# A decoder layer on eight cores: the order of the first shared weight tiles, and where weight tiles are cast from DRAM to DRAM

### Which function is being tuned?

```python
def swiglu(x, w_gate, w_up, w_down):
    return (jax.nn.silu(x @ w_gate) * (x @ w_up)) @ w_down

def reference(x, ...):                      # x (8, 4096, 1024) float32, D_FF = 2816, one layer
    h = rms_norm(x, ffn1_norm_g[l])
    x = x + 0.5 * swiglu(h, ffn1_w_gate[l], ffn1_w_up[l], ffn1_w_down[l])
    h = rms_norm(x, mix_norm_g[l])
    proj = h @ w_in[l]                      # 1024 x 2328
    z_a, q, k_c, v_c, k_s, v_s, k_w, v_w, g = jnp.split(proj, SPLIT_OFFSETS, axis=-1)
    y_a = gmlp_mixer(jax.nn.gelu(z_a), ...) # gating inside 128-position chunks
    y_b = nsa_mixer(q, k_c, v_c, k_s, v_s, k_w, v_w, g, ...)
                                            # compressed, top-16 selected and window branches, 8 heads x 64
    x = x + jnp.concatenate([y_a, y_b], axis=-1) @ w_out[l]
    h = rms_norm(x, ffn2_norm_g[l])
    x = x + 0.5 * swiglu(h, ffn2_w_gate[l], ffn2_w_up[l], ffn2_w_down[l])
    return rms_norm(x, final_norm_g[l])
```

### What was edited?

In the stretch of shared tiles block 0 and block 1 now take each tile directly one after the other, where block 0 was one tile ahead. The squares of block 1 stand behind tiles 1 to 4 in pairs, and their sum, root and scaling, and the work on the bias tables, move with that. SyncE asks for block 1's x when block 0's x has landed, where it waited for the sixth weight tile. Of the second feed-forward's tiles, those with odd numbers are cast from DRAM to DRAM at two of three weight uses of feed-forward 4, where it was one of two; those with even numbers, which were stored from SBUF in feed-forward 3, are now cast from DRAM to DRAM in feed-forward 6. In the last block two kinds of small copies (the mask rows into QS, and the transposed output yT) move from VectorE to ScalarE.

```diff
--- before.py
+++ after.py
@@ -177,7 +177,7 @@
 ).split()
 NW = 10
 DMAS = (
-    ["cg", "csp", "cpl", "xend", "copy0", "copy1", "fst", "tabld", "selm", "wtv", "wtr", "ptv", "ptr", "wtvst", "wtrst"]
+    ["cg", "csp", "cpl", "xend", "copy0", "copy1", "copy2", "fst", "tabld", "selm", "wtv", "wtr", "ptv", "ptr", "wtvst", "wtrst"]
     + ["xld%d" % k for k in (1, 2)]
     + ["xin%d" % k for k in range(4)]
     + ["xlp%d" % k for k in range(3)]
@@ -336,19 +336,19 @@
 def first_groups():
 
     alone = [(0, f) for f in range(EARLY)]
-    both = [(0, EARLY)] + [t for f in range(EARLY, NF - 1) for t in ((0, f + 1), (2, f))] + [(2, NF - 1)]
+    both = [(n, f) for f in range(EARLY, NF) for n in (0, 2)]
     G = first_tiles(tile_groups(alone + both))
+    for f in range(1, 5):
+        G[8 * f + 7][1].extend(square(4, 2 * f - 2) + square(4, 2 * f - 1))
+    G[8 * 4 + 7][1].extend(total(4))
+    G[8 * 5 + 3][1].extend(root(4))
     for k in range(8):
-        G[8 * 3 + 7 + 3 * k][1].extend(square(4, k))
-    G[8 * 6 + 5][1].extend(total(4))
-    G[8 * 6 + 7][1].extend(root(4))
-    for k in range(8):
-        G[8 * 7 + 4 + 2 * k][1].append(("hn", 4, k))
-    G[100][1].append(("wst",))
-    G[108][1].append(("tab",))
+        G[8 * 5 + 7 + 2 * k][1].append(("hn", 4, k))
+    G[64][1].append(("wst",))
+    G[72][1].append(("tab",))
     for i in range(6):
-        G[136 + 16 * i][1].append(("tabl", i))
-    G[256][1].extend([("tabs",), ("qf", 0)])
+        G[104 + 16 * i][1].append(("tabl", i))
+    G[224][1].extend([("tabs",), ("qf", 0)])
     return G
 
 
@@ -641,7 +641,12 @@
 
     if w[0] in ("gate", "up") and w[1] == 0:
         return w[2] < EARLY
-    return w[0] in ("gate", "up", "dn") and w[1] == 1 and w[2] % 2 == 1
+    return w[0] in ("gate", "up", "dn") and w[1] == 1
+
+
+def copy_group(w):
+
+    return 0 if w[1] == 0 else 1 if w[2] % 2 else 2
 
 
 def casts(w):
@@ -675,10 +680,11 @@
 _early = [(kind, 0, f) for f in range(EARLY) for kind in ("gate", "up")]
 for _i, _w in enumerate(_early):
     COPY_AT["gate", 0, EARLY + 1 + _i] = _w
-_later = [weight_of(u) for u in USES if u[1] == 1 and u[0] in ("gate", "up", "dn") and copied(weight_of(u))]
-_beside = [u for u in USES if u[1] == 4 and u[0] in ("gate", "up", "dn")]
-for _i, _w in enumerate(_later):
-    COPY_AT[_beside[2 * _i]] = _w
+for _group, _n in ((1, 4), (2, 6)):
+    _later = [weight_of(u) for u in USES if u[1] == 1 and u[0] in ("gate", "up", "dn") and copy_group(weight_of(u)) == _group]
+    _beside = [u for u in USES if u[1] == _n and u[0] in ("gate", "up", "dn")]
+    for _i, _w in enumerate(_later):
+        COPY_AT[_beside[_i + _i // 2]] = _w
 assert all(w in COPY_AT.values() for w in CAST if copied(w))
 
 
@@ -1305,15 +1311,11 @@
             act.activation(out=PT[t % 6][:, :], in_=psb[bank_of["sc", t]][:, :], func=AF.Exp, scale=0.125).then_inc(*S["ex"].up(t))
 
         def qm(c, g):
-            if c >= 28:
-                return
             sr = slice(64 * (1 - g), 64 * (1 - g) + 64)
             q.wait_ge(*S["nst"].at(c, g))
             act.copy(out=QS[sr, g, c % 4, :, :], in_=psb[bank_of["nst", c, g]][sr, 0:128].unsqueeze(1).to_broadcast([64, 4, 128])).then_inc(*S["qm"].up(c, g))
 
         def yc(c):
-            if c >= 28:
-                return
             ci = c % 4
             q.wait_ge(*S["ytr"].at(c))
             act.copy(out=yT[:, 4:8, 128 * ci:128 * ci + 128],
@@ -1632,21 +1634,6 @@
                 q.wait_ge(*S["ytr"].at(c - 1))
             v.tensor_tensor(out=ybb[:, 256 * g:256 * g + 256], in0=y_of(g), in1=stp[:].rearrange("p h d -> p (h d)"), op=ALU.add).then_inc(*S["yb2"].up(c, g))
 
-        def qm(c, g):
-            if c < 28:
-                return
-            sr = slice(64 * (1 - g), 64 * (1 - g) + 64)
-            q.wait_ge(*S["nst"].at(c, g))
-            v.tensor_copy(out=QS[sr, g, c % 4, :, :], in_=psb[bank_of["nst", c, g]][sr, 0:128].unsqueeze(1).to_broadcast([64, 4, 128])).then_inc(*S["qm"].up(c, g))
-
-        def yc(c):
-            if c < 28:
-                return
-            ci = c % 4
-            q.wait_ge(*S["ytr"].at(c))
-            v.tensor_copy(out=yT[:, 4:8, 128 * ci:128 * ci + 128],
-                          in_=psb[bank_of["ytr", c]][:, :].rearrange("p (a q) -> p a q", a=4)).then_inc(*S["yc"].up(c))
-
         def oa(b, d):
             x = xb[b % 3]
             q.wait_ge(*S["om"].at(b, d))
@@ -1656,7 +1643,7 @@
         walk(dict(wst=wst, tabs=tabs, qf=qf, kce=kce, add=add, hn=hn, t=t_step, act=act_step, dr=dr_step, qk=qk, vw=vw, vn=vn, gadd=gadd, hg=hg, kc32=kc32_step, kct=kct,
                   vc=vc, lmax=lmax, lrec=lrec, imp0=lambda c, g: imp(c, g, 0), imp1=lambda c, g: imp(c, g, 1), imp2=lambda c, g: imp(c, g, 2),
                   imp3=lambda c, g: imp(c, g, 3), max1=max1, mrep=mrep, max2=max2, ns=ns, coef=coef, yb0=yb0, wrec=wrec, wcoef=wcoef, wtmp=wtmp, yb1=yb1,
-                  srec=srec, scoef=scoef, stmp=stmp, yb2=yb2, qm=qm, yc=yc, oa=oa))
+                  srec=srec, scoef=scoef, stmp=stmp, yb2=yb2, oa=oa))
 
 
     def gpsimd_program(q):
@@ -1732,7 +1719,7 @@
                 if u[1]:
                     q.wait_ge(*used(USES[i - NW]))
                 w = COPY_AT[u]
-                p.dma_start(out=tile_in(w, scr), in_=tile_in(w, dr)).then_inc(*S["copy%d" % w[1]].dma(w))
+                p.dma_start(out=tile_in(w, scr), in_=tile_in(w, dr)).then_inc(*S["copy%d" % copy_group(w)].dma(w))
             if u not in BY_CAST:
                 continue
             if i == 2:
@@ -1776,7 +1763,8 @@
             for k in range(4):
                 sp.dma_start(out=xb[0][:, k, :], in_=dr["xT"][128 * k:128 * k + 128, 0:TB]).then_inc(*S["xin%d" % (k // 2)].dma(k))
             norm_vectors()
-            q.wait_ge(*landed(USES[5]))
+            for k in range(4):
+                q.wait_ge(*S["xin%d" % k].all())
             load_x(1)
             const("rbt", rbx[0:32, :], dr["rbt"])
             const("oh", ohs, dr["c_oh"])
@@ -1823,7 +1811,7 @@
             if u in BY_CAST:
                 continue
             if copied(weight_of(u)):
-                q.wait_ge(*S["copy%d" % (u[1] % 2)].all())
+                q.wait_ge(*S["copy%d" % copy_group(weight_of(u))].all())
             else:
                 i0 = USE_INDEX[STORED_AT[weight_of(u)]]
                 q.wait_ge(*S["Wst%d" % (i0 % NW)].at(i0))
```

### Where does the old version spend its time?

One profiled execution on the slowest core, in us unless ns is written; L12 is line 12 of the kernel. 1 busy time (PEld: TensorE's weight loads), 2 busy tenths in 40 slices (PEclk: granted clock), 3 DMA queues, 4 the chain that ended last, 5 costly groups with the idle time before them and its releaser, 6 DMA issues.

```text
span 3002.7 us, 58207 instructions; the slowest of 8 cores (2953.6 to 3002.7 us)
## 1 busy us (share of the span) xinstructions
PE 2891.9 (96%) x18982; PEld 1412.8 (47%) x18982; DVE 1387.6 (46%) x2966; ACT 1519.5 (51%) x2784; POOL 295.3 (10%) x531
## 2 busy tenths in 40 slices
PE   6999899998999999999999999999999999999998
PEld 2444444454444544455444554445544555445543
DVE  3333563544535554554645436454364543543253
ACT  2115451443425652366525765267752688569831
POOL 4321322212120000001000010000100000000000
PEclk8889999999999999999999999999999999999999
DMA  8978989978794454534453345532445323431254
GB/s 161 177 137 166 189 165 160 177 169 204 185 212 136 119 169 143 160 96 149 130 185 113 88 146 160 160 99 82 140 159 164 95 80 105 147 95 55 68 168 129
DMA packets 219211, 423.53 MB, mean 141 GB/s; under 512 B 28803, under 2 KB 49667, under 8 KB 217324
## 3 DMA queue, kind: packets, MB, share of 16 engines
q1 hardware_dynamic: 159468, 286.86, 32.6%
q0 software_dynamic: 56432, 130.71, 22.5%
q10 hardware_dynamic: 3024, 2.25, 0.4%
HBM read 447.56 MB, written 60.36 MB: 169 GB/s over the span
## 4 chain that ended last, share of the span: by engine, by line
PE 85%; DMA 7%; DVE 3%; issue 2%; ACT 1%; POOL 1%; DVEq 0%; SPq 0%; ACTq 0%; POOLq 0%
PE psb L918 19%; PE psb L942 19%; PE psb L929 19%; PE psb L1073 10%; PE psb L1099 6%; PE psb L1125 3%; PE psb L956 2%; PE psb L1075 2%; DMA W<-wu 2%; PE psb L972 2%; PE psb L980 1%; DMA W<-wo 1%; DVE rstd L1411 1%; DMA W<-wfm 1%; DVE QS L1467 1%
## 5 line engine op out<-in xcount | busy, mean ns | idle before, releaser
L1305 ACT ACTIVATE PT<-psb 128x512 bf16<-128x512 f32 x1452 | 822.0, 599 | 395.0 <-PE psb L1073 300.9
L918 PE MATMUL psb<-hF,W 128*128 128x512 bf16 x2640 | 713.5, 383 | 6.9 <-DVE actT L1448 2.3
L929 PE MATMUL psb<-hF,W 128*128 128x512 bf16 x2640 | 712.7, 384 | 7.5 <-DMA W<-wu 5.9
L942 PE MATMUL psb<-actT,W 128*128 128x512 bf16 x2640 | 661.7, 384 | 4.1 <-DMA W<-scr_wd 2.1
L1432 DVE SCALAR_TENSOR_TENSOR th<-th,psb 128x512 f32<-128x512 f32 x352 | 241.8, 687 | 605.4 <-ACT th L1207 604.9
L1207 ACT ACTIVATE th<-psb 128x512 f32<-128x512 f32 x352 | 210.0, 597 | 584.0 <-PE psb L918 574.1
L1073 PE MATMUL psb<-QS,KS 128*128 128x512 bf16 x1056 | 395.9, 379 | 0.9 <-ACT PT L1305 0.6
L1099 PEld LDWEIGHTS psb<-Vs,PT 128*128 128x128 bf16 x4224 | 264.4, 98 | 235.2 <-issue 8.3
L929 PEld LDWEIGHTS psb<-hF,W 128*128 128x128 bf16 x2640 | 243.6, 98 | 252.1 <-issue 37.6
L942 PEld LDWEIGHTS psb<-actT,W 128*128 128x128 bf16 x2640 | 241.5, 99 | 245.1 <-issue 35.4
L918 PEld LDWEIGHTS psb<-hF,W 128*128 128x128 bf16 x2640 | 240.4, 98 | 240.0 <-issue 33.5
(11 more groups left out here) (196 smaller groups left out, 2591.7 us busy)
## 6 DMA issues: line engine op xcount, KB each, us to landing
W<-scr_wg SPq DMA_DIRECT2D x282, 256.0 KB, 2.8
W<-scr_wu SPq DMA_DIRECT2D x282, 256.0 KB, 2.9
W<-scr_wd SPq DMA_DIRECT2D x200, 256.0 KB, 3.0
W<-scr_wd SPq DMA_DIRECT2D x100, 192.0 KB, 2.7
W<-scr_wfm SPq DMA_DIRECT2D x72, 256.0 KB, 5.4
W<-wd POOLq DMA_DIRECT2D x56, 256.0 KB, 7.4
W<-scr_w SPq DMA_DIRECT2D x56, 256.0 KB, 5.6
outT<-xb POOLq DMA_DIRECT2D x56, 256.0 KB, 3.9
```

The lines of the kernel that those rows point to most:

```text
L918: mm = pe.matmul(psb[bank_of["gate", n, f]][:, :], lhsT=wt[:, k, :], rhs=norm_source(ni)[:, k, :], start=k == 0, stop=k == 7)
L929: mm = pe.matmul(psb[bank_of["up", n, f]][:, :], lhsT=wt[:, k, :], rhs=norm_source(ni)[:, k, :], start=k == 0, stop=k == 7)
L942: mm = pe.matmul(psb[bank_of["dn", n, d]][:, :], lhsT=wt[:, f - 8 * s, :], rhs=acts(n, f), start=f == 0, stop=f == NF - 1)
L1305: act.activation(out=PT[t % 6][:, :], in_=psb[bank_of["sc", t]][:, :], func=AF.Exp, scale=0.125).then_inc(*S["ex"].up(t))
```

### How long did it take before?

| | |
|---|---|
| median of three runs | 2986.54 us (2980.67 to 3147.83) |
| profiled execution | 3004.33 us, span of its slowest core 3002.7 us |
| spans of the cores in it | 2953.6 us (core 2) to 3002.7 us (core 6) |
| TensorE (PE) busy | 2891.9 us, 96% |
| ScalarE (ACT) busy | 1519.5 us, 51% |
| VectorE (DVE) busy | 1387.6 us, 46% |
| GpSimd (POOL) busy | 295.3 us, 10% |
| share of the chain that ended last | PE 85%, DMA 7%, DVE 3% |
| granted TensorE clock | 0.979 on core 6, 0.993 on core 2 |

### Faster or slower?

Change in run time: -0.23%.

The changed kernel took 2976.79 us (median; 2986.54 us before). The ratio of the times is 0.9977, with a 95% interval of 0.9969 to 0.9986: a gain of 0.2%, some 7 us by the ratio and 10 us by the medians. In some executions of both kernels the cores of one die, or of both, show a lower granted clock and the time is up to 17% longer; ratios, traces and pairs of cores are compared without these.

A forecast was written before the change was run, and what follows sets the result against it. TensorE, busy 96% of the span, was taken to bound the kernel. 2986.5 - 5 - 4 + 2 + 1 = 2980.5, lowered to 2978 us as repeated times might lie lower; range 2955 to 2995, within 2%: 0.96.

The forecast's parts named there:

- 5 us won in the opening: Opening: earlier x of block 1 removes most of TensorE's wait for its squares' sum, 4 to 10 us; weights later; 5 left.
- 4 us won in block 1's second feed-forward: In 750 to 900 us, even tiles' stores leave and odd copies end earlier: 4 of 8.4 us idle come back.
- 2 us lost beside block 2's attention: In about 950 to 1250 us, 34 new copies run at DMA share 0.48: 2 us lost by late weight tiles.
- 1 us lost in the last: Last attention: twelve copies move to ScalarE, 7 us more work there; its exponentials come later at times, 1 us lost.
- the prediction's way to the other side: ScalarE blocks on x in tile 1, weights starve, dense copies delay tiles beside both attentions: 20 us in all, 3006 us.

### Why the total was right and its parts were not

The prediction was 2978 us. Its terms, 5 us won in the opening, 4 us won in block 1's second feed-forward, 2 us lost beside block 2's attention and 1 us lost in the last, give 2980.5 us; the last 2.5 us were taken off because repeated times might lie lower. Measured were 2976.8 us. On the cores that set the time, the terms came out as 3 us won, 13 us won, nothing lost and 2 us won, and 11 us were lost beside block 1's attention, where the sum had no term. That the total fits is luck: errors of +9 and -11 us nearly cancel.

- The main cause of the measured time: GpSimd's queue now issues the casts of block 1's output weights before TensorE needs them, which won 13 us in one stretch, and the denser copies that make this possible cost 11 us in the stretch before it. Together these are 2.5 us; 3 us came in the opening and 2 us in the last attention. The won stretch goes from block 1's output product over its second feed-forward to the start of the sixth. Cut at the same matmuls of TensorE (the 3600th and the 4800th), it went from 237.6 us to about 224 us on the cores that set the time, the slower ones of each pair of cores: TensorE's idle time in it fell from 18 to 7 us and its busy time by 3 us. TensorE's waits in this stretch on core 3 (us, times, longest), before and then after:

```profile
PE psb L1125 <- DMA W<-wo: 7.9, 3, 5.8
PE psb L929 <- DMA W<-wu: 3.1, 2, 1.7
...
PE psb L942 <- DMA W<-scr_wd: 1.7, 1, 1.7
...
PE psb L1021 <- DMA W<-scr_w: 3.4, 2, 2.8
PE psb L948 <- DMA W<-scr_wd: 2.1, 2, 1.6
```

  The wait for the output weights (wo) is gone, on core 1, the faster of its pair, as well (6.3 us before). By parts, as ratios to the kernel before: the even tiles' part alone 0.9965, the opening alone 0.9978, the denser odd copies alone 0.9985. With everything but the opening it is 0.9986, with everything but the even tiles' part 0.9969, with everything but the denser copies 0.9961. So the even tiles' part brings the most alone, but is not what the changed kernel misses most; both it and the denser copies shorten this one stretch.

- The opening, "5 us left". The direction holds: block 1's x was asked for earlier, TensorE's wait for the sum of its squares fell (15.0 us to none on one core, 12.5 to 3.6 on another), and weights came later in its place, as the prediction said (7.5 us of waits for them before and 16.9 after on the first of these). The size is 6 to 7 us by the opening alone (0.9978), and 3 us by the stages of the slower cores. With the opening alone its first two stages took 360 us there, no less than before (358 and 362 us), so where the slower cores gained is not shown.

- Block 1's second feed-forward, "4 of 8.4 us should come back". This term was mis-sized: 13 us came back. It was read from a window that began behind the largest wait: on core 6, from which it was read, TensorE sat idle 8.6 us for wo behind 720 us, and the window began at 750. And the cause was sought in DMA traffic and in when the copies end; what held the casts of wo up was their place in GpSimd's queue. Before, on core 0, GpSimd's queue read so (start, us, what, idle time before it and what ended it):

```profile
685.12 0.52 POOL L1735 DMA_DIRECT2D scr_wd<-wd  x1 [3.02 <-PE psb L942]
685.66 4.46 POOL L1701 DMA_DIRECT2D outT<-xb  x8
697.95 4.24 POOL L1705 DMA_DIRECT2D xb<-xT  x8 [7.83 <-DMA outT<-xb]
702.18 3.20 POOL L1746 DMA_DIRECT2D W<-wo  x6
```

  and after, on core 3:

```profile
657.14 0.52 POOL L1722 DMA_DIRECT2D scr_wd<-wd  x1 [1.49 <-PE psb L935]
673.47 0.57 POOL L1688 DMA_DIRECT2D outT<-xb  x1 [15.81 <-DVE xb L1425]
...
688.66 4.24 POOL L1692 DMA_DIRECT2D xb<-xT  x8 [5.90 <-DMA outT<-xb]
700.48 0.53 POOL L1733 DMA_DIRECT2D W<-wo  x1 [7.58 <-PE psb L948]
```

  Before, each copy of a tile waited in the queue for TensorE to pass a point; the last did so at 685 us, and block 0's store, all eight parts ready and issued in one go, stood behind it, then its landing, then the reload, then six casts of output weights in a burst without a wait, so their buffers were free. The first stood at 702.2 us, 2.6 us after the stretch had begun (699.6). Now the copies end at 657 us, the store goes out as its parts become ready, and the casts wait for TensorE alone; the first stands at 700.5 us, 10 us ahead of the stretch (710.7). TensorE comes to this place 11 us later on this core, after its waits before it; but on core 1, which wasn't held up there, the casts also stand 10 us ahead of the stretch, where they stood 1 us behind its start. When, in the kernel before, only the store and the reload were moved behind the casts, the wait for wo went too, which shows that the place in the queue was its cause; but 9.0 us of waits for the projection's tiles came up, and the ratio was 0.9990. The Trainium skill says in DMA: Bandwidth & Descriptors, under SWDGE vs HWDGE vs iDMA, that a DMA that casts can only be issued by GpSimd; this case agrees in that every load that casts (from wg, wu, wd, wo) stands in GpSimd's queue, with the stores, the copies and their waits.

- The even tiles' part of that stretch is argued, not shown. Before, GpSimd waited 40.8 us in 700 to 950 us for stores of these tiles to land before it might cast into their buffers again; with those stores gone it did not, and TensorE's 6.3 us of waits for the tiles behind wo on core 3 went. But with everything changed except the even tiles GpSimd waits 33.2 us for such stores, and TensorE waits under 2 us for those tiles, in a stretch of 221 to 226 us, as short as in the changed kernel. So GpSimd's waits for stores alone hold nothing up once its queue is early, and the bytes that left the stretch are a rival that no run excludes.

- The term that the sum lacked: the denser copies' cost beside block 1's attention. "I count 2 us lost by late weight tiles" was said of the new copies beside block 2's attention. There nothing was lost: 180.5 us before and after, with the DMA share up from 0.48 to 0.56. For the odd tiles' denser copies, beside block 1's attention, the sum had nothing, though the prediction's way to the other side named delays beside both attentions. There the DMA share was 0.86 already and rose to 0.90 (core 3); the stretch (1600th to 3600th matmul) went from 341.7 us to 350 to 355 us on the slower core of a pair, and TensorE waited for tiles that SyncE loads. Its waits on the slowest core, changed kernel, 356 to 711 us:

```profile
PE psb L935 <- DMA W<-scr_wu: 6.6, 2, 5.0
PE psb L948 <- DMA W<-wd: 4.1, 5, 1.4
...
PE psb L924 <- DMA W<-scr_wg: 2.0, 1, 2.0
```

  Of these the kernel before has the 3.8 us for wd alone. The waits are 9 us of the 13 us that this core lost; TensorE's busy time grew by 3.6 us for the same matmuls, and its granted clock was 0.94 in 540 to 600 us (1.00 before). The slower cores had this loss in every run with the denser copies (347.9 to 355.8 us) and not in those without (340.7 to 347.5 us). What it buys is the end of the wait for wo: for the two stretches together the slower cores took 574 to 575 us with the sparse copies and all else changed, and 567 to 579 us with the dense ones, in two executions. Whether the changed kernel would be faster without the denser copies stays open: 0.9961 without them stands against 0.9977 and, from two executions on another chip, 0.994 for the whole.

- The last attention, "1 us lost". The sign was wrong: this stage is 2.1 us shorter (340.0 to 337.9 us) on every core at the full clock, in the runs that had this part and in none that lacked it; no run had this part alone. The mask copy itself takes 581 ns on ScalarE and 695 ns on VectorE. Two of TensorE's waits on VectorE, 0.8 us for vtmp and 0.7 us for ybb on core 3, are gone, 1.5 of the 2.1 us; VectorE did the mask copy ahead of such work. The waits for ScalarE's exponentials, which the prediction feared, grew by 0.2 us only. The mechanism is inferred: a copy stands in a chain between two products of TensorE, where its delay counts, and the busy share of its engine does not tell it.

- The parts don't add. Alone they are worth 0.22, 0.15 and 0.35%, and the last block's 0.07%, which is 0.79%, or 24 us; the whole gave 0.23% where it was first timed. The even tiles and the denser copies shorten the same stretch (to 227 to 232 and 225 us on slower cores; together 224), and the denser copies give 8 to 13 us back. The rest of the gap is open: it was measured over several chips, on which the kernel before took means from 2983 to 2995 us, and by two executions on one of them the whole gave 0.6%.

### What carries over to other kernels?

When a transfer starts is decided here by what stands before it in its engine's queue: copies that need nothing themselves, paced by a wait on TensorE, held up the store and the six casts behind them. Look at each issuing queue for bursts (several issues in a row with no wait): the buffers of that burst were free, and the queue was late. Waits in such a queue are a cause only if TensorE waits for what stands behind them: 33 us of them cost nothing that shows in one kernel of this case. Read the stretch before and behind the place of a change for the largest wait, compare kernels by stages cut at the same matmul and not at the same microsecond, and do so on the cores that set the time.

### What did the runs show of the hardware that was not expected?

What one core of a pair wins in time, the other loses. Over 64 pairs of cores in 19 executions of the changed kernel, all with a granted clock of 0.99 or more, the spans of cores 0 and 1, 2 and 3, 4 and 5, 6 and 7 differ by 29.8 us on average, and their correlation is -0.87; for cores of different pairs of a die it is 0.00. Either core can be the slower one (the odd core was in 27 of 64). The kernel before has this too, with 21 to 25 us and correlations of about -0.7 on three chips. In one execution of the changed kernel the stretch of the dense copies read so on core 3 and then on core 2, the slower and the faster of one pair (PE, PEld, DVE, ACT and POOL busy, clock, DMA share, GB/s):

```profile
540.00:600.00 60.00, 48.86 (x296) 22.92 (x295) 22.03 (x54) 25.61 (x45) 11.76 (x15) 0.94 0.99 176
...
540.00:600.00 60.00, 60.00 (x419) 30.17 (x418) 29.57 (x77) 30.97 (x57) 7.94 (x16) 1.00 0.97 190
```

TensorE stood idle 11.1 us of these 60 on core 3 and not at all on core 2, at nearly the same DMA share, with 176 GB/s against 190; in 355 to 540 us it was 164 against 180 GB/s. (Core 2 is ahead by 16 us where that stretch of work starts and by 35 us where it ends, so these are not the same matmuls.) The Trainium skill says in HBM Reference, under Specifications (TRN2), that the two NeuronCores of a domain share its bandwidth. The correlation agrees with that; that it is this bandwidth and nothing else that a pair shares, no run shows. What was not expected is that it is uneven: in this execution the slower core of a pair was the slower one in each stretch up to the start of feed-forward 6, and from there on, where the DMA share is about 0.6 and less, both take the same time (180.5 us in the first such stretch). The metric is the slowest core, so a change that adds traffic where the DMA engines are nearly full is paid by the slower core of a pair: here it lost 11 us beside block 1's attention and the faster one lost about 1.
